# Last recurrence scans moved into attention, V and K copies reordered and split between engines, squared decay by Square, gelu over two PSUM banks

**Profile.** The page is one execution under the profiler, slowest core; times in us unless marked ns, Lnnn a source line. Parts: engine busy times, 40 slices in busy tenths (PEclk is TensorE's granted clock), DMA queues, the critical chain, the costliest instruction groups (busy, mean ns, idle before and its releaser), DMA issues.

```text
span 1891.2 us, 34094 instructions; the slowest of 8 cores (1883.3 to 1891.2 us)
## 1 busy us (share of the span) xinstructions
PE 1718.7 (91%) x11884; PEld 869.5 (46%) x11884; DVE 1267.9 (67%) x1493; ACT 1221.0 (65%) x1377; POOL 358.0 (19%) x634
## 2 busy tenths in 40 slices
PE   4676599999999999999997667999999999999998
PEld 2322255557644444444553224555674444444443
DVE  3869973445588989844546998444457988897322
ACT  4599999999744454423536999999995444543111
POOL 3600141221211111112340004212121111110000
PEclk9878799999999999999999788999999999999999
DMA  9300051444746455437452001434474454542332
GB/s 239 58 1 0 23 117 31 110 110 115 150 51 63 55 56 63 51 88 227 149 114 69 0 23 38 101 82 106 106 155 79 52 66 51 65 53 51 130 107 98
DMA packets 201205, 156.09 MB, mean 83 GB/s; under 512 B 163792, under 2 KB 170704, under 8 KB 201040
## 3 DMA queue, kind: packets, MB, share of 16 engines
q0 software_dynamic: 109728, 47.07, 21.4%
q1 hardware_dynamic: 91312, 106.84, 20.1%
HBM read 149.02 MB, written 33.55 MB: 97 GB/s over the span
## 4 chain that ended last, share of the span: by engine, by line
PE 55%; ACT 20%; DVE 10%; issue 10%; DMA 3%; POOL 1%; ACTq 0%; DVEq 0%; SPq 0%; POOLq 0%
PE ps L875 19%; PE ps L891 14%; ACT PT L1165 11%; PE ps L779 7%; DVE acc L1544 4%; DVE acc L1540 4%; PE ps L755 4%; PE ps L828 3%; PE ps L639 2%; PE ps L627 2%; PE ps L596 1%; PE ps L662 1%; ACT acc L1197 1%; DMA w_in_f<-w_in 1%; ACT ra L1119 1%
## 5 line engine op out<-in xcount | busy, mean ns | idle before, releaser
L875 PE MATMUL ps<-hnT,wupb 128*128 128x512 bf16 x2816 | 608.8, 379 | 0.0
L1165 ACT ACTIVATE PT<-ps 128x1024 bf16<-128x1024 f32 x512 | 496.2, 1022 | 16.9 <-PE ps L779 9.8
L875 PEld LDWEIGHTS ps<-hnT,wupb 128*128 128x128 bf16 x2816 | 275.3, 98 | 330.8
L1197 ACT ACTIVATE acc<-ps,CST 128x1024 f32<-128x1024 f32 x176 | 208.6, 1199 | 192.6 <-PE ps L875 191.8
L779 PE MATMUL ps<-QT,KT 96*128 96x512 bf16 (+1 forms) x1280 | 304.7, 335 | 15.4 <-ACT PT L1165 10.3
L1540 DVE SCALAR_TENSOR_TENSOR acc<-ps,CST,acc 128x1023 f32<-128x1023 f32 (+1 forms) x176 | 225.2, 1280 | 48.7 <-ACT acc L1197 44.1
L1544 DVE SCALAR_TENSOR_TENSOR acc<-ps,CST,acc 128x1023 f32<-128x1023 f32 (+1 forms) x176 | 225.8, 1283 | 18.7 <-DVE acc L1540 0.5
L828 PEld LDWEIGHTS ps<-VA,PT 128*128 128x128 bf16 x4096 | 191.8, 97 | 95.7 <-issue 2.4
L828 PE MATMUL ps<-VA,PT 128*128 128x65 bf16 x4096 | 207.3, 193 | 0.4 <-ACT PT L1165 0.4
L1242 ACT ACTIVATE ysq<-yo 128x1024 bf16<-128x1024 f32 x32 | 33.8, 1056 | 207.2 <-DVE yo L1564 207.2
L1934 POOL DMA_DIRECT2D wupb<-w_up x88 | 78.1, 894 | 461.3 <-PE ps L875 413.0
(11 more groups left out here) (188 smaller groups left out, 2055.6 us busy)
## 6 DMA issues: line engine op xcount, KB each, us to landing
wupb<-w_up POOLq DMA_DIRECT2D x88, 256.0 KB, 6.7
xt<-x SPq DMA_DIRECT2D x32, 512.0 KB, 7.3
h1t<-x SPq DMA_DIRECT2D x32, 512.0 KB, 4.6
out<-h1t SPq DMA_DIRECT2D x32, 512.0 KB, 2.7
hr<-out SPq DMA_DIRECT2D x32, 512.0 KB, 4.7
out<-yo SPq DMA_DIRECT2D x32, 512.0 KB, 3.0
wdbA<-w_down POOLq DMA_DIRECT2D x22, 256.0 KB, 7.6
wdbB<-w_down POOLq DMA_DIRECT2D x18, 256.0 KB, 7.6
```

Of the source, the lines that this page charges most:

```text
L875: i = e.matmul(bank(part * 4 + t), wupb[j % 2][:, k, part * 128:(part + 1) * 128], hnT[:, t, k, :], start=k == 0, stop=k == 7)
L1165: e.activation(out=PT[g % 4][:, :].rearrange("p (a b) -> p a b", a=2), in_=PS[:, 2 * (g % 2):2 * (g % 2) + 2, :], func=AF.Exp).then_inc(*E ...
L1197: i = e.activation(out=acc[part][:, hf * HT:(hf + 1) * HT].rearrange("p (a b) -> p a b", a=2), in_=PS[:, part * 4 + hf * 2:part * 4 + hf * ...
```

**Timings so far.**

| what | value |
|---|---|
| time, median of 3 runs | 1892.57 us (1891.61 lowest) |
| time of the profiled execution | 1892.81 us |
| its span, slowest core | 1891.2 us (cores 1883.3 to 1891.2) |
| busy: PE, DVE, ACT, POOL | 1718.7, 1267.9, 1221.0, 358.0 us |
| exp of attention, 128x1024 | 512 of 1022 ns |
| scan of 128x1024 (150 to 300 us) | 2.29 to 2.35 us |
| product before a scan, 128x1024 | 1.21 us |
| copy of V, 128x512, and of half a K tile, 64x512, by DVE | 689 and 682 to 693 ns |
| first exp of attention in sequence 0 | 239.90 us |

**Computes.**

```python
def rg_lru(xc, w_a, b_a, w_x, b_x, lam, reverse):
    r = sigmoid(heads(xc) @ w_a + b_a)
    i = sigmoid(heads(xc) @ w_x + b_x)
    log_a = -LRU_C * r * softplus(-lam)
    a = exp(log_a)
    u = sqrt(-expm1(2.0 * log_a)) * (i * xc)
    return scan(h[t] = a[t] * h[t-1] + u[t], axis=1, reverse=reverse)

def hybrid_mixer(xn, ...):
    lru_x, lru_g, q_lat, kv_lat, k_rope = split(xn @ w_in)
    xc = depthwise_conv(lru_x, ...)                      # 4 taps
    y_lru = gelu(lru_g) * (rg_lru(xc, forward) + rg_lru(xc, reverse))
    q = rms_norm(q_lat) @ w_uq                           # 8 heads, 64 + 32 with rope
    k_nope, v = split(rms_norm(kv_lat) @ w_ukv)          # 8 heads, 64 + 64
    y_mla = softmax(q k^T / sqrt(96)) v                  # 2048 x 2048 per head, k_rope shared
    return concat(rms_norm(y_lru), rms_norm(y_mla)) @ w_o

h = x + hybrid_mixer(rms_norm(x), ...)
h = h + (silu(conv(g)) * conv(val)) @ w_down             # g, val = split(rms_norm(h) @ w_up)
out = rms_norm(h)
```

**Patch.** The last two scans of the LRU (chunk 3, second pair), with their sum and output, go behind the K copies of heads 0 to 3 and between the first divisions of attention. The score of the first group is issued after all 16 V products instead of after the ninth. Four V products go ahead of the transposes of q. VectorE takes the scaling of q of block 3 and two of the four K tiles of heads 0 and 1. The LRU computes exp(log a) once and takes its square by Square, where it computed two exp. Gelu covers two PSUM banks at a time. QT gets a third buffer, and the two matmuls of each half of a later query block go into two groups. Not shown: new SBUF addresses, w_o loaded in three parts, and a wait on the stores of h1 moved from VectorE to GpSimd's queue.

```diff
-    QT = [sb(f"QT{i}", R + 106496 + 8192 * i, BF16, [8, 512]) for i in range(2)]
-    KT = [sb(f"KT{i}", R + (16384, 40960)[i], BF16, [4, T]) for i in range(2)]
-    VA = sb("VA", R + 122880, BF16, [NB * 8, 66])
-    QST_AT = (36352, 65536, 69120, 72704)
...
+    QTC = [sb(f"QT{i}", R + (144896, 114688, 106496)[i], BF16, [8, 512]) for i in range(3)]
+    QT = [QTC[0], QTC[1], QTC[2], QTC[1]]
+    KT = [sb(f"KT{i}", R + (16384, 40448)[i], BF16, [4, T]) for i in range(2)]
+    VA = sb("VA", R + 56832, BF16, [NB * 8, 66])
...
-    K_AT = {5: 4, 6: 5, 9: 6, 10: 7, 11: 8, 12: 9, 20: 10, 21: 11, 23: 12, 24: 13, 27: 14, 28: 15}
+    K_AT = {2: 4, 3: 5, 4: 6, 5: 7, 7: 8, 8: 9, 24: 10, 25: 11, 27: 12, 28: 13, 31: 14, 32: 15}
+    Q_AT = {35: 4, 39: 5, 43: 6, 47: 7, 57: 8}
+    STAT_AT = 51
...
+    def k_bank(u):
+        return (1, 3)[u] if u < 2 else 6 + u % 2
...
-                if blk % 4 == 0 and blk >= 8:
-                    e.wait_ge(*SMM.at(s, 64 * (blk // 4 - 1) - 1))
-                e.dma_start_transpose(out=QT[blk // 4 % 2][:, :, (blk % 4) * 128:(blk % 4 + 1) * 128],
+                if blk == 12:
+                    e.wait_ge(*SMM.at(s, 127))
+                e.dma_start_transpose(out=QT[blk // 4][:, :, (blk % 4) * 128:(blk % 4 + 1) * 128],
                                       in_=qsl[blk % 2][:, :, :].rearrange("p h d -> p (h d)")).then_inc(*QTD[blk % 4].tick(s, blk))
...
             def v_mm(s, v):
-                if v == 0:
-                    e.wait_ge(*SCN.at(s, 3, 1, 1))
-                if v >= 2:
+                if v < 2:
+                    e.wait_ge(*QND.at(s, 3, v))
+                elif v in (10, 11):
+                    e.wait_ge(*KEV.at(s, v - 8))
+                else:
                     e.wait_ge(*VAD.at(s, v - 2))
-                else:
-                    e.wait_ge(*QNP.at(s, 3, v))
                 i = e.matmul(bank(6 + v % 2), ckvT[:, tk(v)], w_ukv_b[:, 512:1024], start=True, stop=True)
...
             def q_transpose(s, blk):
-                if blk < 3:
-                    e.wait_ge(*QNP.at(s, blk, 1))
-                else:
-                    e.wait_ge(*QTE.at(s, 0))
+                e.wait_ge(*QNP.at(s, min(blk, 2), 1))
+                if blk == 3:
+                    e.wait_ge(*QND.at(s, 3, 1))
                 e.wait_ge(*QPE.at(s, blk, 1))
                 for h in range(8):
-                    i = e.transpose(bank16((0, 2, 4, 0)[blk])[0:96, h * 128:(h + 1) * 128], qst[blk][:, h, :], IDENT[:, :])
+                    i = e.transpose(bank16((0, 2, 4, 5)[blk])[0:96, h * 128:(h + 1) * 128], qst[blk][:, h, :], IDENT[:, :])
                 i.then_inc(*QTP.tick(s, blk))
 
             def k_mm(s, u):
                 if u == 0:
                     e.wait_ge(*SCN.at(s, 3, 0, 1))
-                if u < 3:
+                if u < 2:
                     e.wait_ge(*QNP.at(s, u, 1))
-                else:
-                    e.wait_ge(*KEA.at(s, 0))
...
+                elif u < 4:
+                    e.wait_ge(*VAD.at(s, u + 6))
+                elif u < 6:
+                    e.wait_ge(*VAD.at(s, u + 10))
                 else:
                     e.wait_ge(*KEV.at(s, u - 2))
                 hp, t = u // 4, u % 4
...
+            def later_q_mm(s, blk, half, first=0, last=2):
...
+                for k in range(first, last):
                     i = e.matmul(bank(6 + half)[:, 0:384], cqT[:, k, tk(blk)], w_uq_b[:, k, half * 384:(half + 1) * 384], start=k == 0, stop=k == 1)
...
                 if 4 <= p and p + 5 < NB:
-                    if t == 4:
-                        later_q_mm(s, p + 5, 0)
-                    if t == 11:
-                        later_q_mm(s, p + 5, 1)
+                    if t in (4, 5):
+                        later_q_mm(s, p + 5, 0, t - 4, t - 3)
+                    if t in (11, 12):
+                        later_q_mm(s, p + 5, 1, t - 11, t - 10)
...
                 e.wait_ge(*WUKV.at(s))
+                for v in range(4):
+                    v_mm(s, v)
                 k_mm(s, 0)
                 q_transpose(s, 0)
                 k_mm(s, 1)
                 q_transpose(s, 1)
+                q_transpose(s, 2)
+                q_transpose(s, 3)
+                for v in range(4, 10):
+                    v_mm(s, v)
                 k_mm(s, 2)
-                e.wait_ge(*QNP.at(s, 3, 1))
-                fill(4, 7)
                 k_mm(s, 3)
-                q_transpose(s, 2)
-                fill(2, 7)
-                q_transpose(s, 3)
-                for v in range(NB):
+                e.wait_ge(*KEA.at(s, 1))
+                for v in range(10, NB):
+                    if v < 13:
+                        fill(1, 3)
                     v_mm(s, v)
-                    if v == 4:
-                        e.wait_ge(*KEA.at(s, 2))
-                    if 4 <= v < 9:
-                        fill(1, 5)
-                    if v == 8:
-                        e.wait_ge(*KPED[0].at(s, 3))
-                        e.wait_ge(*QTE.at(s, 3))
-                        e.wait_ge(*KEA.at(s, 3))
-                        score(s, 0)
-                    if v == 9:
-                        score(s, 1)
-                    if v in (11, 13, 14):
-                        attention(s, {11: 0, 13: 1, 14: 2}[v])
-                for g in range(3, NG):
+                e.wait_ge(*KPED[0].at(s, 3))
+                e.wait_ge(*QTE.at(s, 3))
+                score(s, 0)
+                score(s, 1)
+                for g in range(NG):
...
-            def gelu(s, c, t):
-                e.wait_ge(*FG.at(s, c, t))
-                e.activation(out=yTl[:, c, t * 512:(t + 1) * 512], in_=bank(t), func=AF.Gelu_apprx_tanh).then_inc(*GG.tick(s, c, t))
+            def gelu(s, c, hf):
+                e.wait_ge(*FG.at(s, c, 2 * hf + 1))
+                i = e.activation(out=yTl[:, c, hf * HT:(hf + 1) * HT].rearrange("p (a b) -> p a b", a=2), in_=PS[:, 2 * hf:2 * hf + 2, :], func=AF.Gelu_apprx_tanh)
+                i.then_inc(*GG.tick(s, c, hf))
...
-                e.activation(out=q[:, :], in_=r[:, :], func=AF.Exp, bias=COEF1[:, col:col + 1], scale=COEF1[:, col:col + 1]).then_inc(*AEX.tick(s, c, p, it, 0))
-                e.activation(out=r[:, :], in_=r[:, :], func=AF.Exp, bias=COEFH[:, col:col + 1], scale=COEFH[:, col:col + 1]).then_inc(*AEX.tick(s, c, p, it, 1))
-
-            def lru_sqrt(s, c, p):
-                for it in range(2):
-                    q = a2_of(s, c, p, it)
-                    e.wait_ge(*AEX.at(s, c, p, it, 1))
-                    e.activation(out=q[:, :], in_=q[:, :], func=AF.Sqrt, bias=QTR, scale=-0.25).then_inc(*ASR.tick(s, c, p, it))
+                e.activation(out=r[:, :], in_=r[:, :], func=AF.Exp, bias=COEFH[:, col:col + 1], scale=COEFH[:, col:col + 1]).then_inc(*AEX.tick(s, c, p, it))
+
+            def lru_square(s, c, p, it):
+                e.wait_ge(*AEX.at(s, c, p, it))
+                e.activation(out=a2_of(s, c, p, it)[:, :], in_=ra_of(s, c, p, it)[:, :], func=AF.Square).then_inc(*ASQ.tick(s, c, p, it))
+
+            def lru_sqrt(s, c, p, it):
+                q = a2_of(s, c, p, it)
+                e.wait_ge(*ASQ.at(s, c, p, it))
+                e.activation(out=q[:, :], in_=q[:, :], func=AF.Sqrt, bias=QTR, scale=-0.25).then_inc(*ASR.tick(s, c, p, it))
...
-                    for t in range(4):
-                        gelu(s, c, t)
-                    lru_sqrt(s, c, 0)
+                        lru_square(s, c, 0, 0)
+                        lru_square(s, c, 0, 1)
+                    for hf in range(2):
+                        gelu(s, c, hf)
+                    lru_sqrt(s, c, 0, 0)
+                    lru_sqrt(s, c, 0, 1)
...
+                    lru_square(s, c, 1, 0)
+                    lru_sqrt(s, c, 1, 0)
+                    lru_square(s, c, 1, 1)
+                    lru_sqrt(s, c, 1, 1)
+                for blk in range(3):
...
                 table_for_exp(s, 4)
                 k_evacuate(s, 0)
                 q_evacuate(s, 0)
                 k_evacuate(s, 1)
-                q_evacuate(s, 1)
-                k_evacuate(s, 2)
-                k_evacuate(s, 3)
-                q_evacuate(s, 2)
-                q_evacuate(s, 3)
+                for blk in range(1, 4):
+                    q_evacuate(s, blk)
...
+            def q_nope_last(s):
+                for n in range(2):
+                    q4 = bank(6 + n)[:, 0:384].rearrange("p (h d) -> p h d", h=4)
+                    e.wait_ge(*QRP.at(s, 3, n))
+                    e.tensor_scalar(out=qst[3][:, n * 4:(n + 1) * 4, 0:64], in0=q4[:, :, 0:64], scalar1=QSCALE, scalar2=None, op0=ALU.mult).then_inc(*QND.tick(s, 3, n))
...
-                    if c == 3:
-                        for blk in range(4):
-                            q_rope(s, blk)
-                    lru_scan(s, c, 1, 0)
-                    lru_scan(s, c, 1, 1)
                     if c + 1 < 4:
+                        lru_scan(s, c, 1, 0)
+                        lru_scan(s, c, 1, 1)
```

(153 more changed lines are left out.)

4 lines of the change are left out of this document (removed).

**Estimate beforehand.** ScalarE and VectorE bind the recurrence, ScalarE's exps attention. For two sequences, +2 to +5 us for attention's later start less its regained gaps, recurrence -1, query products -1: about +1, so 1893.5 us, range 1886.5 to 1899.5.

**Outcome.** New time over old: 1.0172, so slower.

The changed kernel took 1923.67 and 1925.18 us; the ratio to the kernel before is 1.0172, with a 95% interval of 1.0155 to 1.0188. The profiled execution took 1925.18 us, with a span of 1923.6 us on its slowest core against 1891.2 us before. The forecast was 1893.5 us with a range up to 1899.5: the change stays within 2%, but the time lies outside the range.

A forecast was written before the change was run, and what follows sets the result against it.

The forecast's parts named there:

- that attention, once started, would run at least as well as before: Attention after its first exp: starts with less beside it and wins back about 0.5 us of gaps.
- smoother query products: Query products of TensorE in attention: 1 us gained in the sum for two sequences.
- The clock: Transposes of q before attention: 1.06 us each at TensorE's lowered clock; at full clock, with cheap squares, 1886 us in all.
- The handover: From recurrence to attention: first exp near 242.5 us instead of 239.90, 1 to 3 us later, behind V and K copies.
- The recurrence: LRU ahead of attention, ScalarE and VectorE both binding: 1 us gained in the sum for two sequences.
- the 32 replaced exps: Recurrence, both sequences: Square at 1.05 to 1.09 us gives 1 to 3 us; a waiting sqrt takes back about 1.
- Gelu over two banks: Recurrence: covering two banks at a time gives almost nothing.

**Why the prediction was wrong.**

The measured outcome is 1.7% slower (1.0172, 1.0155 to 1.0188), 32 us. Its main cause is the new order of VectorE's work inside attention, which puts divisions ahead of the copies that TensorE waits for. With that order put right and nothing else changed the kernel took 1899.64 us instead of 1924; with that order, and the groups at which TensorE issues its later products, put into the kernel before, alone, it took 1912.45 us instead of 1891.63. The second cause is a low clock of TensorE at the start of attention: filling matmuls in front of it gave back 6 us.

**The step that failed: that attention, once started, would run at least as well as before.** The prediction took attention as one exp of ScalarE a group, looked at when the first exp runs, and gave what follows a gain of about 0.5 us a sequence, since fewer copies were left beside it, and of another 1 us in all for smoother query products. It measured 13.8 and 13.0 us longer. It passed over the part of the diff that reorders what was left. TensorE issues K products 10 to 15 and the later query products between its groups, in the order of its list, and each needs a PSUM bank that a copy of VectorE frees. Before, K copies 8 to 13, all that products 10 to 15 need, stood ahead of the division of item 2 (an item is eight groups, one head of 512 queries, and its division waits for TensorE to finish the last of them). After, K copies 8 to 11 stand behind that division, which can only start when group 23 is done, and TensorE asks for K copy 8 at group 24. In this way TensorE waited 8.3 us for VectorE between 262 and 312 us in sequence 0, where it had waited for none. Scores run only two groups ahead of the exps, so waits of 1.7 to 2.5 us reach ScalarE: its waits for TensorE in that stretch are 13.3 us against 0.8. That the matmuls of TensorE start and complete in program order is also what the Trainium skill says, "PSUM — Partial Sum Buffer", section "Engine vs sequencer instructions"; the trace agrees, with the scores held back behind K product 14 until 282.58 us, though the exp that frees their PSUM banks had ended near 280.3.

**The clock, told as a matter of the handover only.** The prediction reckoned with a lowered clock for the transposes of q, but not for what comes behind. Behind each of the four waits the granted clock fell: around the second it was 1.00 from 278 to 283 us with TensorE busy for 2.12 of 5 us, and 0.66 in the next 5 us, a mixture of its two levels, 1.2 and 2.4 GHz. At the start of attention the clock was 0.50, the lower level, from 238 to 248 us, after 5 us in which TensorE was busy for 2.98; before the change it was 1.00 there. At 0.50 a group took 1.30 us (exps at 244.57 and 245.87 us) instead of the 1.0 us that an exp of ScalarE sets. Filling matmuls between the V and K products held the clock at 1.00 there and gave back 6 us in both sequences together. The Trainium skill, "TensorE: Matmul & The Clock Gate", section "HAM oscillation — how this bites in real kernels", describes a kernel whose waits for DMA, of about 3 to 5 us, lower the clock once for every tile. The trace here shows the same succession with shorter waits, for VectorE: 1.7 to 2.5 us of waiting and a clock of 0.66 behind it, four times between 262 and 312 us. What share of the 25 us is the waits themselves and what share the low clock behind them was not separated: no run kept the one without the other.

**The handover: right.** The prediction let VectorE resume its V copies near 232 us, end the 14th near 241.5 and ScalarE start the first exp near 242.5, against 239.90 before, since ten V copies and four half K copies still had to follow the transposes. The trace has 230.7, 240.5 and 242.19. From the end of the last sqrt to the first exp it took 13.1 us before and 15.9 after, in both sequences: 2.8 us more, inside the 1 to 3 us of the forecast. ScalarE was indeed ready early: it stood idle for 6.74 us before that first exp. That the first exp itself comes 2.3 us later in sequence 0, close to the forecast 2.6, is partly luck: the recurrence had started 2.1 us earlier on that core than on the slowest one of the kernel before, and took longer.

**The recurrence: the sign was wrong.** The prediction gave the 32 replaced exps 1 to 3 us and took off 1 us for the sqrt that waits for a Square; in its sum the term stood as 1 us gained. Square was even cheaper than thought: 1042 ns where the second exp had taken 1231, and a pair of them 1.99 us from start to end, so the step is 0.95 us and not the 1.05 to 1.09 of the forecast. ScalarE's busy time from 150 to 200 us fell from 48.65 to 46.47 us. But from the first tanh to the end of the last sqrt of sequence 0 the slowest core took 132.5 us (93.81 to 226.27) where it had taken 130.9 (95.93 to 226.79), 1.6 us more; in sequence 1 it was 1.0 us more, and over all eight cores the median in sequence 0 grew by 1.3. The time that ScalarE saved turned into waiting for TensorE: its waits for it between 150 and 200 us grew from 1.2 to 3.2 us, and TensorE's granted clock there was 0.77 where it had been 0.81. In chunk 2 ScalarE's convolution step for the second half waited 1.05 us where it had waited 0.55, and behind that step now stand one exp and two Squares where two exps had stood, since both Squares of the pair come last: from the start of the step to the end of the last sqrt it was 7.99 us instead of 6.97. No run took the Squares out alone, so how the loss divides between their place and the rest stays open. Gelu over two banks takes 1.02 us against 0.52 for each bank; with the wait for its second pair of banks it is 2.25 us from start to end against 2.06, which gives nothing, as forecast.

**What the rest of the change is worth.** With VectorE's order put right and the clock held up by filling matmuls, the kernel with all other parts of the change took 1893.98 us, 1.0011 (1.0001 to 1.0021) of the kernel before. That this lies next to the forecast of 1893.5 us is luck in part: attention gained 1.6 us in each sequence where 1 us had been forecast, the recurrence lost where it should have gained, and the filling matmuls are no part of the change.

**What to carry to other kernels.**

When a list of one engine is reordered, follow each item to the engine that waits for it, and ask whether something now ahead of it waits for that same engine: a copy that frees a bank for TensorE, put behind a division that needs TensorE's latest result, makes both stand still once a round, however idle the two engines are on average. The margin is the time between the end of the copy and the product that needs it; here it had been 0.5 to 2.0 us, and a wait of 1.7 to 2.5 us took its place, with a lookahead of two groups of 1 us. And price such a wait above its length, as TensorE's clock may be lower behind it. Where an engine saves time, look for what it waits for next: the cheaper Squares gave ScalarE 2 us of idle time in 50 and the recurrence none.

**What the runs showed of the hardware that was not expected.**

Behind each of four waits of TensorE of 1.7 to 2.5 us the granted clock fell to 0.66 for some 5 us, in a stretch where it had been 1.00 throughout before the change. Square of 128x1024 float32 in SBUF took 1042 ns, sqrt with a bias from SBUF 1144 ns, and exp of the same tile with a scale and a bias from SBUF 1230 ns. Square brought no load of a function table of its own: behind an exp the next load is that of the sqrt, as before the change, and between two sqrt there is none.
